# Retention heads: three gate multiplications ahead of the last block's statistics, the transposes one beat later

### What does this kernel compute?

```python
            o = retention_chunkwise(q, k, v)
            mu = jnp.mean(o, axis=-1, keepdims=True)
            var = jnp.mean(jnp.square(o - mu), axis=-1, keepdims=True)
            o = (o - mu) * lax.rsqrt(var + EPS)
            o = merge_heads(o).astype(h.dtype) * jax.nn.silu(g)
            y = o @ ret_w_out[i]
```

### What does the change do?

VectorE's generator, when it comes to the last of the four output blocks, multiplies the first three blocks by their gates before it waits for that block. (The condition that stood there, `if gated[h]`, ran a similar call where the gate projection had ended by then.) `gate(n)` multiplies the blocks that remain until `n` are left. All three generators get one more `yield` between the end of the gate projection and the transposes.

```diff
--- before.py
+++ after.py
@@ -1079,6 +1079,7 @@
                 while not gated[h]:
                     yield
                 yield
+                yield
                 for et in range(4):
                     B = 4 + et % 2
                     b = bank(B)
@@ -2573,8 +2575,8 @@
 
                 for tb in range(NB):
                     b = PS[6 + tb % 2]
-                    if gated[h]:
-                        gate(NB - tb)
+                    if tb == 3:
+                        gate(1)
                     ve.wait_ge(*rtm[("o", h, tb)])
                     e.bn_stats(BN[:, tb, 0:6], b[:]).then_inc(*rtv(("b1", h, tb)))
                     ve.wait_ge(*rtv[("b1", h, tb)])
```

### What does the profiler show before the change?

The page is one execution under the profiler, slowest core; times in us unless marked ns, Lnnn a source line. Parts: engine busy times, 40 slices in busy tenths (PEclk is TensorE's granted clock), DMA queues, the critical chain, the costliest instruction groups (busy, mean ns, idle before and its releaser), DMA issues.

```text
span 1745.9 us, 23413 instructions
## 1 busy us (share of the span) xinstructions
PE 1704.2 (98%) x9537; PEld 1424.9 (82%) x9537; DVE 1074.7 (62%) x1570; ACT 729.5 (42%) x1102; POOL 194.7 (11%) x165
## 2 busy tenths in 40 slices
PE   9999998999999999999999999999999999999997
PEld 6776777798798888888898887888898888888886
DVE  6888887756368927837776643456465535354445
ACT  5643345764263322312353232223265645263362
POOL 0354544030030000000100000000010000000001
PEclk9999999999999999999999999999999999999999
DMA  5111112441132332332322222323122122222221
GB/s 200 62 50 37 50 62 72 133 140 54 49 97 73 108 109 81 101 108 81 131 76 100 84 73 92 96 67 109 52 86 84 62 84 76 82 85 73 84 73 49
DMA packets 45146, 147.70 MB, mean 85 GB/s; under 512 B 4976, under 2 KB 8944, under 8 KB 45040
## 3 DMA queue, kind: packets, MB, share of 16 engines
q1 hardware_dynamic: 45040, 146.21, 25.8%
HBM read 144.09 MB, written 2.10 MB: 84 GB/s over the span
## 4 chain that ended last, share of the span: by engine, by line
PE 85%; DVE 11%; issue 2%; ACT 1%; DMA 0%; POOL 0%; SPq 0%; DVEq 0%; ACTq 0%
PE ps L478 21%; PE ps L483 21%; PE ps L480 21%; PE ps L479 21%; DVE sl L1924 2%; DVE acc L2127 1%; DVE ca L1981 1%; DVE y L2325 1%; DVE xl L2342 1%; DVE h L2335 0%; PE ps L1087 0%; ACT sh L1248 0%; DVE ca L1975 0%; DMA raw<-in_wqkv 0%; DVE pad L1970 0%
## 5 line engine op out<-in xcount | busy, mean ns | idle before, releaser
L1248 ACT ACTIVATE sh<-raw 128x1024 fp32r<-128x1024 f32 x260 | 271.0, 1052 | 392.9 <-PE ps L480 268.8
L1924 DVE TENSOR_TENSOR sl<-raw,sh 128x1024 fp32r<-128x1024 f32 x260 | 328.0, 1269 | 128.6 <-ACT sh L1248 128.6
L478 PE MATMUL ps<-xh,sh 128*128 128x512 f32 (+1 forms) x664 | 265.9, 401 | 0.6 <-DVE km L2269 0.6
L480 PE MATMUL ps<-xl,sh 128*128 128x512 f32 (+1 forms) x664 | 255.7, 385 | 0.0
L479 PE MATMUL ps<-xh,sl 128*128 128x512 f32 (+1 forms) x664 | 255.2, 384 | 0.0
L478 PE MATMUL ps<-sh,xh 128*128 128x512 f32 x384 | 152.5, 397 | 0.0
L479 PE MATMUL ps<-sh,xl 128*128 128x512 f32 x384 | 149.7, 390 | 0.0
L480 PE MATMUL ps<-sl,xh 128*128 128x512 f32 x384 | 149.6, 390 | 0.0
L478 PEld LDWEIGHTS ps<-xh,sh 128*128 128x128 f32 x664 | 125.5, 189 | 27.2 <-issue 2.0
L480 PEld LDWEIGHTS ps<-xl,sh 128*128 128x128 f32 x664 | 125.6, 189 | 25.3
L479 PEld LDWEIGHTS ps<-xh,sl 128*128 128x128 f32 x664 | 125.8, 189 | 23.3 <-issue 1.4
(11 more groups left out here) (416 smaller groups left out, 3392.6 us busy)
## 6 DMA issues: line engine op xcount, KB each, us to landing
raw<-in_wup SPq DMA_DIRECT2D x44, 512.0 KB, 3.5
raw<-in_wdn SPq DMA_DIRECT2D x24, 512.0 KB, 3.4
raw<-in_rqk SPq DMA_DIRECT2D x16, 512.0 KB, 3.9
raw<-in_rv SPq DMA_DIRECT2D x16, 512.0 KB, 3.5
raw<-in_rg SPq DMA_DIRECT2D x16, 512.0 KB, 4.3
raw<-in_rout SPq DMA_DIRECT2D x16, 512.0 KB, 3.5
raw<-in_sv SPq DMA_DIRECT2D x16, 512.0 KB, 3.5
raw<-in_sg SPq DMA_DIRECT2D x16, 512.0 KB, 3.4
```

The source lines that it names most:

```text
L478: e.matmul(dst, wh, ah, start=start, stop=False, skip_group_check=True)
L480: return e.matmul(dst, wh, al, start=False, stop=stop, skip_group_check=True)
L1248: e.activation(SH[j % NSPL][:], RAW[j % NRAW][:], ACT.Copy).then_inc(*hi(j))
L1924: e.tensor_tensor(SL[j % NSPL][:], RAW[j % NRAW][:], SH[j % NSPL][:].bitcast(F32), ALU.subtract).then_inc(*lo(j))
```

### How fast was the old version?

| what | value |
|---|---|
| time, median of 3 runs | 1748.7 us (1747.55 to 1748.98) |
| the profiled execution: time, span | 1747.65 us, 1745.9 us |
| TensorE matmuls, busy (share of the span) | 1704.2 us (98%) |
| VectorE, busy | 1074.7 us (62%) |
| ScalarE, busy | 729.5 us (42%) |
| GpSimd, busy | 194.7 us (11%) |

### What was predicted before the run?

The prediction took TensorE to bound the kernel where the change acts, in the retention stage. Its sum was 1748.7 - 3.1 = 1745.6 us, with a range of 1744.5 to 1747.5 us.

### What happened to the run time?

New time over old: 0.9979, so close to no change.

| kernel | median, us | lowest to highest | runs |
|---|---|---|---|
| before | 1747.56 | 1743.18 to 1750.03 | 19 |
| after | 1744.57 | 1740.03 to 1746.99 | 19 |

The ratio of after to before is 0.9979, with a 95% interval of 0.9971 to 0.9987: faster by 0.21%, between 0.13% and 0.29%. The medians lie 2.99 us apart (0.17%) and the means 3.67 us (0.21%, 1747.50 to 1743.83). The profiled execution of after took 1746.99 us, with a span of 1745.2 us; it is the slowest of its 19, so its span says little beside that of before. What can be compared is the stretch in which the change acts.

A forecast was written before the change was run, and what follows sets the result against it.

The forecast's parts named there:

- only the transposes' waits could be won, and only in odd heads: Retention stage, heads' transposes: TensorE's loads waited 3.3 us for gated blocks, which fits two odd heads.
- The size in the traces: First eight transposes: 2.55 us in an odd head, 1.02 us in an even one; 1.53 us a head, 3.1 us in all.
- the moved multiplications fit into VectorE's idle time: Ahead of the last block's statistics: three multiplications, 1.89 us, go into 2.92 us idle; last gated block at about 1250.5.
- the later transposes make no new wait: One beat later, about 2.1 us of matmuls, transposes meet finished blocks; another output projection round precedes its fifth block's read.
- the way to a slower kernel that was named: Even heads: ScalarE and VectorE wait before the next rotations; 3.8 us reaching TensorE in both gives about 1753 us; slower 0.04.
- the outcome lies within 0.2%: Whole kernel: time changes by no more than 0.2%, chance 0.61; faster by over 0.2% had 0.35.
- a bound of 3.5 us: Whole kernel: the gain that divides within 0.2% from faster by over 0.2%; the forecast gain lay just under it.
- The starting time: Whole kernel: the time of the kernel before from which the gain was subtracted, 1748.7 us.

The follow-up runs named there:

- the second measurement: The kernel before, unchanged, measured in 35 executions on one chip beside the four follow-up kernels: median 1747.46 us (1743.14 to 1749.97).

### Why was the prediction right and where it was wrong?

The main cause of the outcome: in heads 1 and 3 TensorE lost about 1.5 us each at the transposes, because the multiplications that give them their gated blocks stood behind the last block's statistics and came too late; after the change it doesn't. Between two weight slabs that both programs share, ahead of head 0's transposes and behind head 3's, the change took the time from 307.15 to 304.12 us; this is the stretch named below. Each half of the change does this alone: with the multiplications moved and no later beat the stretch took 304.14 us, with the later beat and the multiplications left in place 304.12 us.

- **That only the transposes' waits could be won, and only in odd heads: right.** With the change in the odd heads alone the stretch took 304.12 us, the same as with it in all four.
- **The size in the traces, 1.53 us a head and 3.1 us in all, from 2.55 us for the first eight transposes of an odd head against 1.02 us in an even one: right.** The stretch gained 3.03 us, 1.51 us of it at head 1, and nothing was given back behind it.
- **That the moved multiplications fit into VectorE's idle time: right.** The idle time ahead of the last block's statistics fell from 2.92 to 1.12 us. With the multiplications moved alone the last gated block was done at 1250.44 in a trace 0.20 us ahead of before's there; 1250.5 had been forecast. Before, VectorE had stood idle for 2.92 us ahead of those statistics, while the three blocks lay normalised from 1244.35 on, and multiplied them only at 1249.76. The Trainium skill says on the page "PSUM — Partial Sum Buffer", in the section "Engine vs sequencer instructions", that VectorE's queue is strictly first in, first out. The trace agrees: the multiplications stood behind a wait that they didn't need.
- **That the later transposes make no new wait: right.** In the trace after TensorE's matmuls wait for nothing from 940 to 1280 us. VectorE comes 1.4 us later to head 3's query, and none of that reached TensorE, so the way to a slower kernel that was named (a beat of 3.8 us in each even head, 1753 us) didn't occur.
- **That the outcome lies within 0.2%: wrong.** This is the step that failed. The sum put the gain at 3.1 us, 0.4 us under a bound of 3.5 us, and 0.61 was set on "within 0.2%". The measured ratio is 0.9979, faster by 0.21%, with an interval from 0.13% to 0.29%, clear of no change. As a term of the sum, the 3.1 us came out as 3.67 us between the means and as 2.99 us (0.17%) between the medians, while the stretch gave 3.03 us. So the wait was sized rightly, and the step from it to a side of the bound left out the scatter of the measured time, which is larger than the 0.4 us that the sum kept from the bound. Four kernels with the same gain of 3.0 us in the stretch (the whole change, the later beat alone, the multiplications moved alone, the change in odd heads alone) measured ratios of 0.9979, 0.9981, 0.9989 and 0.9989; all four intervals hold the 0.9983 that 3.03 us of 1747.5 us would give. The interval of the whole change holds the bound too, so which side of it the ratio came to lie on is no sign of another mechanism.
- **The starting time, 1748.7 us: too high.** It was the median of three runs; 19 runs gave 1747.56 us. These 1.14 us are more than the 1.03 us between the predicted 1745.6 us and the measured 1744.57 us, and they put the measured median at the very edge of the range, whose low end was 1744.5 us. That it still lies inside, by 0.07 us, is luck.

The scatter goes with the granted clock, and in the traces it lies ahead of the change. In the six profiled executions (before, after and four variants of them) the weight slab ahead of head 0's transposes is rounded from a time between 963.75 and 967.88 us on. The two that are earliest there are the two with the highest mean granted clock over the first 300 us, 0.96 and 0.97 where the others have 0.95. From the slab behind head 3 to the last two additions to `h` it is 469.7 us in all six. Grouped by the mean granted clock of each execution, 15 runs of before at 0.991 averaged 1747.67 us and 7 at 0.990 averaged 1749.07 us, while 4 at 0.994 averaged 1743.25 us. At 0.991 the 9 runs of after averaged 1744.98 us, 2.7 us less than before at the same clock. Five of after's 19 runs were at 0.993 or 0.994, and 5 of before's 35 in the second measurement. So the 0.6 us by which the means differ beyond 3.05 us fits a better share of high-clock executions. Whether that share is chance was not settled: the change doesn't touch the early part of the program, but of before only one execution has a trace, and a wait of 1.5 us at the odd heads may in others have drawn a drop of the clock, as one made 1.12 us longer did, with a weight slab's work put ahead of the gate multiplications.

### What carries over to other kernels?

Where TensorE fills a stage, look for the few places where it stands still, and size a change by start times: from the last matmul ahead of the wait to the first one behind it, against the same place without a wait. An engine that works in order should take work whose inputs are ready before it waits for anything else; and where a consumer can come one beat later, that alone may lift the wait, so each of two remedies is worth trying by itself. For a gain as small as the scatter from run to run, compare a stretch between two common points of the traces, and take the starting time from many runs.

### What did the runs show of the hardware?

A longer wait cost more than its length. With one weight slab's 1.22 us on VectorE put ahead of the gate multiplications in the odd heads, TensorE's first transpose came 1.12 us later at each, and from within the transposes TensorE ran for about 3.4 us at a granted clock of 0.50 (1.2 GHz); the shorter wait before didn't draw this in its trace. Together the stretch lost 5.21 us, of which the waits are 2.24 us. The Trainium skill has the rule on the page "TensorE: Matmul & The Clock Gate", in the section "What's actually happening": a clock gate sets the array's clock to half or full by how busy TensorE has lately been. The trace agrees: the 0.50 begins among the transposes, four of which had waited for their blocks (0.96 us once and 0.27 us three times at head 3).
